# Inputs laid out ahead, h turned by halves, logits beside the shared expert, and an end in parts

**Trace summary.** How to read it: one execution, slowest core, us unless ns; L and a number is a source line. 1 busy time by engine, 2 the same in 40 slices (tenths; PEclk the granted TensorE clock), 3 DMA queues, 4 the chain that set the end, 5 groups by cost and what they waited for, 6 DMA issues and landing times.

```text
span 641.0 us, 9954 instructions
## 1 busy us (share of the span) xinstructions
PE 597.1 (93%) x3982; PEld 274.2 (43%) x3982; DVE 249.3 (39%) x666; ACT 132.8 (21%) x287; POOL 13.2 (2%) x40
## 2 busy tenths in 40 slices
PE   3999988999999997899898999999999999999975
PEld 2445556655544434344244344343434434343421
DVE  3899973255762313223314324233222313221222
ACT  4213655103222111012012022020202111110100
POOL 2000012000000000000000000000000000000000
PEclk9999999999999998899988999999999999999998
DMA  9936382994199999999999999799999999999892
GB/s 239 313 94 259 85 194 74 413 422 153 42 365 413 425 423 375 421 433 418 431 413 431 427 422 423 324 434 415 425 428 421 429 420 429 418 431 423 360 391 68
DMA packets 38270, 223.15 MB, mean 348 GB/s; under 512 B 15264, under 2 KB 15296, under 8 KB 21312
## 3 DMA queue, kind: packets, MB, share of 16 engines
q1 hardware_dynamic: 37376, 222.22, 86.5%
q10 hardware_dynamic: 848, 0.29, 0.2%
HBM read 220.27 MB, written 1.05 MB: 345 GB/s over the span
## 4 chain that ended last, share of the span: by engine, by line
PE 87%; DMA 6%; DVE 2%; ACT 2%; issue 1%; SPq 0%; ACTq 0%; POOL 0%; DVEq 0%
PE bank L641 84%; DMA ring<-in_e_w 5%; PE bank L1018 2%; DMA ring<-in_d_skip 1%; DVE ring L1367 1%; ACT reg_c L1129 0%; PE bank L1045 0%; DVE acc L1367 0%; ACT reg_ab L1129 0%; DVE side L1367 0%; PE bank L703 0%; SPq L348 0%; DVE wreg L1367 0%; ACT reg_d L1129 0%; ACT wreg L1129 0%
## 5 line engine op out<-in xcount | busy, mean ns | idle before, releaser
L641 PE MATMUL bank<-ring,wreg 128*32 128x512 f32 (+1 forms) x1312 | 257.4, 602 | 1.6 <-DMA ring<-in_e_w 1.2
L641 PE MATMUL bank<-wreg 128*32 128x512 f32 (+4 forms) x393 | 130.2, 590 | 2.2 <-DMA ring<-in_e_w 2.2
L641 PEld LDWEIGHTS bank<-ring,wreg 128*32 128x32 f32 (+1 forms) x1312 | 72.8, 120 | 108.8 <-issue 107.8
L641 PE MATMUL bank<-wreg,reg_ab 128*128 128x512 f32 (+2 forms) x256 | 92.4, 516 | 2.9 <-ACT reg_ab L1129 1.5
L641 PE MATMUL bank<-reg_ab,wreg 128*64 128x512 f32 (+2 forms) x208 | 79.4, 570 | 1.8 <-DMA ring<-in_e_w 1.0
L1367 DVE TENSOR_TENSOR acc<-acc,bank 128x512 f32<-128x512 f32 x68 | 46.7, 688 | 60.2 <-PE bank L641 59.2
L1367 DVE TENSOR_TENSOR wreg<-wreg,bank 128x256 f32<-128x256 f32 x28 | 11.8, 421 | 142.5 <-ACT wreg L1298 142.5
L641 PE MATMUL bank<-reg_d 128*128 128x512 f32 x136 | 63.2, 604 | 1.9 <-DVE reg_d L1807 1.9
L641 PEld LDWEIGHTS bank<-wreg,reg_ab 128*128 128x128 f32 x256 | 43.1, 190 | 45.3 <-issue 43.2
L1129 ACT ACTIVATE reg_d<-bank 128x512 f32<-128x512 f32 (+1 forms) x45 | 21.4, 477 | 194.6 <-PE bank L1045 100.0
L641 PEld LDWEIGHTS bank<-wreg 128*32 128x32 f32 (+4 forms) x393 | 35.7, 124 | 41.8 <-issue 41.7
(11 more groups left out here) (196 smaller groups left out, 365.6 us busy)
## 6 DMA issues: line engine op xcount, KB each, us to landing
ring<-in_e_w SPq DMA_DIRECT2D x40, 2048.0 KB, 16.7
ring<-in_e_w SPq DMA_DIRECT2D x48, 1024.0 KB, 14.2
wreg<-in_e_w SPq DMA_DIRECT2D x14, 2048.0 KB, 18.8
reg_ab<-in_e_w SPq DMA_DIRECT2D x9, 2048.0 KB, 14.5
wreg<-in_w_in SPq DMA_DIRECT2D x4, 2048.0 KB, 14.4
side<-in_e_w SPq DMA_DIRECT2D x8, 1024.0 KB, 15.1
wreg<-in_e_w SPq DMA_DIRECT2D x8, 1024.0 KB, 14.9
wreg<-in_w_out SPq DMA_DIRECT2D x1, 4096.0 KB, 12.7
```

The costliest lines, as they stand in the source:

```text
L641: return nc.tensor.matmul(out_, lhsT, rhs, start=start, stop=stop, **kw)
```

**Old kernel.**

| what | value |
| --- | --- |
| profiled execution | 642.71 us, span 641.0 us |
| busy: PE, DVE, ACT, POOL | 597.1, 249.3, 132.8, 13.2 us |
| 0 to 20 us: PE, DVE busy; DMA | 9.80, 8.00 us; 232 GB/s at a share of 0.96 |
| 20 to 40 us: PE, DVE busy; DMA | 18.58, 19.18 us; 281 GB/s at 0.87 |
| 40 to 60 us: PE, DVE busy; DMA | 19.90, 19.73 us; 212 GB/s at 0.55 |
| 60 to 80 us: PE, DVE busy; DMA | 18.59, 19.05 us; 67 GB/s at 0.30 |
| 80 to 100 us: PE, DVE busy; DMA | 15.42, 15.59 us; 203 GB/s at 0.76 |
| 120 to 140 us: PE, DVE busy; DMA | 19.12, 8.44 us; 425 GB/s at 1.00 |
| 160 to 180 us: PE, DVE busy; DMA | 19.65, 14.90 us; 112 GB/s at 0.30 |
| 200 to 220 us: PE, DVE busy; DMA | 20.00, 5.90 us; 425 GB/s at 1.01 |
| 630 to 641 us: PE, DVE busy; DMA | 4.58, 3.44 us; 98 GB/s at 0.34 |

**Computes.**

```python
hn = rms_norm(h, g_mix)                                  # (256, 1024)
u, q, k, v = split(hn @ w_in, 4)                         # 512 columns each
y_ssm = s5_mixer(u, lam_re, lam_im, b_re, b_im, c_re, c_im, d_skip, log_step, w_glu, b_glu)
    # 32 groups of 16 channels, 64 complex states; y = Re(C states) + d*u; gelu; y * sigmoid(y @ w_glu + b)
y_att = stick_breaking_attention(rms_norm(q, g_q), rms_norm(k, g_k), v)     # 8 heads of 64
h = h + concat(rms_norm(y_ssm, g_out_ssm), rms_norm(y_att, g_out_att)) @ w_out
ht = rms_norm(h, g_ffn)
scores = sigmoid(ht @ w_router)                          # 64 experts, 4 of 8 groups, top 8 of these
gate = top8 weights / their sum * 2.5
routed = sum over e of gate[:, e] * ((silu(ht @ e_w1[e]) * (ht @ e_w3[e])) @ e_w2[e])    # 1024 -> 256 -> 1024
out = h + routed + (silu(ht @ s_w1) * (ht @ s_w3)) @ s_w2                   # shared expert
```

**Patch.** The host lays out x three times (turned by chunks, rows by chunk, natural rows), the columns of w_in, the state-space parameters and the gains, and the expert weights. The turns of x, the parameters and C on TensorE, and the way of the token norms through DRAM, are gone; GpSimd copies the natural order out of the chunk order. State products, the projection of v and sums of squares (matmuls with one column) are put between other matmuls. h is turned by 128 tokens between output matmuls and the router's logits lie beside the shared expert. The last loads, the last down products and the store are split by halves.

```diff
@@ SyncE: loads
-            for q in range(4):
-                sp.dma_start(acc[32 * q:32 * q + 32, :], xv[q]).then_inc(S["x_in"], 16)
-            wi = I["w_in"].rearrange("o (p k) (n c) -> n (o p) k c", k=KT, n=4)
-            sp.dma_start(w_in[:, 0], wi[0]).then_inc(S["wu_in"], 16)
...
+            sp.dma_start(xT, I["x_turned"].rearrange("p (k t) -> p k t", k=KT)).then_inc(S["xT_in"], 16)
+            wi = I["w_in"].rearrange("n p (k c) -> n p k c", k=KT)
+            sp.dma_start(w_in[:, 0, 0:KT // 2], wi[0, :, 0:KT // 2]).then_inc(S["wu_lo"], 16)
+            sp.dma_start(w_in[:, 0, KT // 2:KT], wi[0, :, KT // 2:KT]).then_inc(S["wu_hi"], 16)
+            sp.dma_start(bc_in, I["bc"]).then_inc(S["bc_in"], 16)
+            sp.dma_start(acc[:, :], I["x_chunks"]).then_inc(S["x_in"], 16)
+            sp.dma_start(x_nat, I["x_rows"]).then_inc(S["nat_in"], 16)
             for n in (1, 2, 3):
                 sp.dma_start(w_in[:, n], wi[n]).then_inc(S[("", "wq_in", "wk_in", "wv_in")[n]], 16)
...
+            def load_last(experts_of, before):
+                for part in range(2):
+                    for p in range(NPAIR):
+                        if part == 0:
+                            sp.wait_ge(S["up_done"], before * NPAIR + (p + 1))
+                        for e in (2 * p, 2 * p + 1):
+                            s, w = HOME13[e], slice(2048 * part, 2048 * part + 2048)
+                            sp.dma_start(room13[s][:, w], w13v[bass.ds(experts_of[e], 1)].rearrange("o p w -> (o p) w")[:, w]).then_inc(
+                                S["last13_in"] if part == 0 else w13_in[s], 16)
+                sp.wait_ge(S["down_done"], before * 2 + 2)
+                for hf in range(2):
+                    for e in range(EB):
+                        s, w = HOME2[e], slice(1024 * hf, 1024 * hf + 1024)
+                        sp.dma_start(room2[s][:, w], w2v[bass.ds(experts_of[e], 1)].rearrange("o p w -> (o p) w")[:, w]).then_inc(
+                            S["last_in"] if hf == 0 else w2_in[s], 16)
...
             sp.wait_ge(S["ops_done"], 4)
             load13(6, EB)
+            sp.dma_start(room13[5][:, 0:2048], w13v[EB + 2, :, 0:2048]).then_inc(S["fifth_in"], 16)
             sp.wait_ge(S["sh_up"], 2)
             load13(4, EB + 1)
-            sp.dma_start(room13[5][:, 0:2048], w13v[EB + 2, :, 0:2048]).then_inc(S["fifth_in"], 16)
@@ GpSimd
+            for k in range(KT):
+                pool.wait_ge(S["xC_odd"] if k % 2 else S["xC_even"], k // 2 + 1)
+                nc.gpsimd.tensor_copy(chunked(hnT[:, k, :]),
+                                      hnC[:, k, :].rearrange("p (a q c) -> p a q c", a=2, q=4)).then_inc(S["xT_ready"], 1)
@@ TensorE: attention
-            project_v(1)
+            project_v(1, range(0, 4))
...
             for m in range(NH // 2):
                 add_logs(2 * m)
-                if m == 3:
-                    s5_output_pair(0)
+                if m == 1:
+                    project_v(1, range(4, KT))
+                if m >= 2:
+                    s5_output_pair(m - 2)
                 add_logs(2 * m + 1)
...
-            s5_output_pair(1)
             s5_output_pair(2)
@@ TensorE: sums of squares, one pair behind each k of project_attention(0) and of project_state(0, 0)
+            def sums_of_squares(sq, col, m):
+                for a in range(2):
+                    last = mm(ps[7][:, col + a:col + a + 1], sq[:, m, 128 * a:128 * a + 128], ones_col, m == 0 and a == 0, m == 3 and a == 1,
+                              skip_group_check=True)
@@ TensorE: h
+            project_state(0, 0)
+            project_state(0, 1)
+            project_state(1, 0)
+            turn_h(0)
+            project_state(1, 1)
+            pe.wait_ge(S["wr_in"], 16)
+            pe.wait_ge(S["h_part"], 1)
+            router_logits(0)
+            turn_h(1)
+            pe.wait_ge(S["sh_in"], 32)
+            shared_up(0, range(0, 2))
+            router_logits(1)
+            shared_up(0, range(2, KT))
             shared_up(1, range(0, 2))
@@ TensorE: the last batch (down_and_combine_last)
+                for hf in range(2):
+                    if hf == 0:
+                        pe.wait_ge(S["last_in"], 16 * EB)
+                    else:
+                        for e in range(EB):
+                            pe.wait_ge(arrived[e], landed[e])
+                    for j in range(2):
+                        for e in range(EB):
+                            last = mm(ps[y_bank(0) + hf][32 * e:32 * e + 32, :], actT[0][:, j, 32 * e:32 * e + 32],
+                                      w2[e][:, hf, j, :], j == 0, j == 1)
+                    last.then_inc(S["down_done"], 1)
+                for hf in range(2):
+                    pe.wait_ge(S["y_act"], it * 2 + (hf + 1))
+                    for a in range(2):
+                        mm(ps[y_bank(a) + hf][:, :], PT[:, a, :], y_s[:, 0, 512 * hf:512 * hf + 512]).then_inc(S["comb_mm"], 1)
@@ ScalarE: squares of the tokens, in chunk order and in natural order
+            for i, (arrived, rows, square) in enumerate((("x_in", acc, reg_b), ("nat_in", x_nat, x_nat))):
+                act.wait_ge(S[arrived], 16)
+                for a in range(2):
+                    nc.scalar.activation(square[:, D * a:D * a + D], rows[:, D * a:D * a + D], ACT.Square,
+                                         accum_out=ssx[:, 2 * i + a:2 * i + a + 1]).then_inc(S["ssx_ready"], 1)
@@ VectorE: the rsqrt, now right ahead of the large products
-            dve.wait_ge(S["ssx_ready"], 2)
-            y = rsqrt_of_mean(ssx, 2, D)
-            nc.vector.tensor_copy(rsx, y).then_inc(S["rsx_ready"], 1)
...
+            dve.wait_ge(S["ssx_ready"], 4)
+            y = rsqrt_of_mean(ssx, 4, D)
+            nc.vector.tensor_copy(rsx4, y).then_inc(S["rsx_ready"], 1)
 
             products(EtV, Bbar, [w[:, L - 1::-1, :] for w in PW], L, False).then_inc(S["Et_ready"], 1)
@@ VectorE: h
+            add_state(0, 0)
+            add_state(0, 1).then_inc(S["h_ready"], 1)
+            scale_h(0)
+            dve.wait_ge(S["oa_added"], 2)
+            add_state(1, 0).then_inc(S["h_part"], 1)
+            turned_h(0)
+            add_state(1, 1).then_inc(S["h_ready"], 1)
+            turned_h(1)
+            scale_h(1)
@@ store
-            for q in range(4):
-                sp.dma_start(out_v[0, q], acc[32 * q:32 * q + 32, 0:D]).then_inc(S["out_done"], 16)
+            sp.dma_start(out_v[:, :, 0:512], accV[:, :, 0:512]).then_inc(S["out_done"], 16)
             sp.wait_ge(S["acc_added"], (x_before + (N_LAST + 2)) * 4)
...
+            sp.dma_start(out_v[0:64, :, 512:D], accV[0:64, :, 512:D]).then_inc(S["out_done"], 16)
```

More of the change, by code:

```diff
@@ L53 @@
 HOME13, HOME2 = (5, 0, 1, 2), (0, 1, 2, 3)
-assert N_FIRST == len(AT13) == len(AT2) and FIRST_PLAIN <= N_FIRST < N_NORMAL - 1
+assert N_LAST == 2 and N_FIRST == len(AT13) == len(AT2) and FIRST_PLAIN <= N_FIRST < N_NORMAL - 1
 def times(rooms, s):
@@ L134, in build @@
         negones = par(128)
[L135 to L141, removed]
+        xT = Em[:, 0:2048].rearrange("p (k t) -> p k t", k=KT)
+        x_nat = Em[:, 2048:4096]
         Kv = ring[0:H, 0:4096].rearrange("p (g n) -> p g n", g=G)
@@ L238, in build @@
         sm = lambda n: piece(small, "small", n)
-        g_mix, g_ffn = sm(KT), sm(KT)
-        gq, gk = sm(1), sm(1)
-        g_os, g_oa, b_glu = sm(4), sm(4), sm(4)
+        gains = sm(2 * KT + 14)
+        g_mix, g_ffn = gains[:, 0:KT], gains[:, KT:2 * KT]
+        g_os, g_oa, b_glu = (gains[:, 2 * KT + 4 * i:2 * KT + 4 * i + 4] for i in range(3))
+        gq, gk = gains[:, 2 * KT + 12:2 * KT + 13], gains[:, 2 * KT + 13:2 * KT + 14]
         ones_col = sm(1)
-        ssx, nm, ny, nt, nh = sm(2), sm(32), sm(32), sm(32), sm(32)
+        ssx, rsx4, nm, ny, nt, nh = sm(4), sm(4), sm(32), sm(32), sm(32), sm(32)
         ssqk = sm(32)
-        rsx, rs_nat = sm(2), sm(2)
+        rsx, rs_nat = rsx4[:, 0:2], rsx4[:, 2:4]
         sso = sm(4)
@@ L297, in y_bank @@
             return 2 + 2 * a
-        rs_dram = nc.dram_tensor("rs_tokens", [T], FP32).ap()
-        out_v = out.rearrange("o (c q a) d -> a q (o c) d", q=4, a=2)
+        out_v = out.rearrange("p (a d) -> p a d", a=2)
+        accV = acc.rearrange("p (a d) -> p a d", a=2)
         block = ctx.enter_context(nc.Block())
@@ L641, in mm @@
                 return nc.tensor.matmul(out_, lhsT, rhs, start=start, stop=stop, **kw)
[L644 to L664, removed]
             for a in range(2):
                 for k in range(KT):
+                    if a == 0:
+                        pe.wait_ge(S["xC_odd"] if k % 2 else S["xC_even"], k // 2 + 1)
+                        if k % (KT // 2) == 0:
+                            pe.wait_ge(S["wu_hi"] if k else S["wu_lo"], 16)
                     last = mm(ps[a][:, :], hnC[:, k, 128 * a:128 * a + 128], w_in[:, 0, k, :], k == 0, k == KT - 1)
                 last.then_inc(S["u_done"], 1)
[L670 to L676, removed]
```

(176 more changed lines are left out.)

141 lines of the change are left out of this document (48 added, 93 removed).

**After the run.** Run time went down by 0.87%.

The changed kernel took 639.89 us (median of 20 runs, 637.06 to 644.63) and the kernel before, in the same rounds, 645.41 us (20 runs, 641.84 to 653.4). The ratio is 0.9913, with a 95% interval of 0.9888 to 0.9938: faster, by 0.9%, and well short of the forecast 627 us. The profiled execution took 639.36 us with a span of 636.4 us, against 641.0 us of before.

What follows compares the result with a forecast made beforehand. VectorE bounds ahead of attention, then the arrival of x's natural rows; the expert stage is TensorE with loads close behind. 642.9 less 11.5 won ahead less 4 at the end gives about 627 us, range 620 to 635.

Steps and rivals of the forecast that it cites:

- the head: Ahead of attention, up to VectorE's large products: parameter chain and first projection start earlier, winning 6 to 6.5 us.
- attention, projection and routing: Middle stages: state matmuls, values and column sums fill TensorE pauses, 3 us; turning h by halves nets 2 us.
- the end: After the last load: half the 5.08 us down products and the 0.70 us copy no longer follow; 3.5 to 4 us.
- way to the other side: Late query weights and natural rows, state products blocking attention, finer last loads costing more: 646 us; 0.03 slower by over 1%.
- the natural rows of x the bound of the large products: In the head: natural rows land near 17 us behind some 5.8 MB; squares and rsqrt bring products to about 21.5.
- four strided scalings: VectorE work ahead of attention that the change removes; part of the 6 to 6.5 us forecast there.
- TensorE's pauses as free to be filled: Attention and output projection: spread state matmuls, values and column sums fill part of TensorE's pauses, 3 us.
- turning h by halves: Between last state product and logits: hides most of 3.5 us; with routing less hidden, 2 us.
- routing has less to hide behind: At the routing: less shared work covers it, so turning h by halves counts 2 us.
- full carry through the expert stage: Expert stage, TensorE with loads close behind: both start earlier by what is won ahead, so about 11.5 us carries through.

**Why the forecast was wrong.**

**What the gain consists of.** The kernel became 0.9% faster (639.89 us, ratio 0.9913, interval 0.9888 to 0.9938) because its stages ahead of the last batch of experts run earlier, by 6.36 us near the end of the last batch but one in the traces. The finer end added nothing: with the last batch put back whole, the kernel took 638.36 us (637.8 to 639.67), with a span of 636.2 us against 636.4 with it. The forecast was 627 us, range 620 to 635. Its direction held, and so did the gain ahead in kind. But the head, up to VectorE's large products, gave 2.0 of 6 to 6.5 us, attention, projection and routing gave 2.2 of 5, and the end cost time instead of giving 3.5 to 4.

**The end: the step that failed.** The forecast gave 3.5 to 4 us to down products, copies and stores by halves. Behind the last load they gave more, 4.6 us (10.7 us instead of 15.3). But the forecast took for granted that the last load lands earlier by what is won ahead. It landed at 625.71 us, before at 625.73, though the work ahead of it was 6.36 us early. The first halves of all four experts' up weights were queued ahead of all second halves, and the first halves of the second pair must wait for an up product that ends near 596 us. So the two second halves of the first pair, 2 MB, which could have gone at once, stood behind that wait. The DMA ran dry at about 590 us and moved 2 GB/s between 592 and 596 us, where before it had moved 442. The 2 MB at 420 GB/s are 5 us. With the same halves issued pair by pair, the last load landed at 620.46 instead of 625.71 us and the kernel took 633.16 us (632.94 to 637.78) with a span of 631.1: the 5.3 us that the order had cost. Counted from the start of the up products of the last pair of the last batch but one, the rest of the kernel took 45.9 us before the change, 47.7 after it, and 42.2 with the halves issued pair by pair. So the split itself is worth 3.7 us, as forecast, and as it was queued it cost 1.8. The forecast had named this as part of its way to the other side (finer loads that cost more than they hide), but had priced it at nothing in the sum.

**The head: 6 to 6.5 us forecast, 2.0 measured.** The forecast let the chain of VectorE work on the state-space parameters start at about 4 us and made the natural rows of x the bound of the large products. The rows were early enough (squared at 19.7 us). The first error was the start: the parameter table, a transfer of 24 KB, was issued at 1.25 us from ScalarE's queue and released its readers only at 8.96 us, as bulk loads were issued beside it; before, the parameters released theirs at 7.95. So the first projection on TensorE started at 11.32 us, not near 7. With the table alone put first in SyncE's queue, it was there by 2.77 us and the large products started at 22.10 instead of 25.96 us: 5.9 us ahead of the kernel before, so the rest of the forecast's head was nearly right. The Trainium skill ("DMA: Bandwidth & Descriptors", section "Issuing engines are not separate DMA queues") says that transfers issued by different engines run on the same 16 DMA engines and interleave. These two traces agree: the table took 7.7 us from issue to landing beside the bulk, under 2 us ahead of it, and the gains, which stayed on ScalarE's queue, took 5.5 us beside the bulk and 2.1 when the bulk was issued 0.46 us later.

**A cost that the forecast did not see.** The forecast counted four strided scalings taken from VectorE and no price for GpSimd doing the copies of the natural token order instead. A scaling of 16 columns on VectorE began at 13.72 us and took 2.13 us instead of 0.17, ending with GpSimd's eighth copy (11.33 to 15.82 us). With the copies on ScalarE it took 0.17 us, and the products started at 23.82 us. The Trainium skill ("SBUF — State Buffer", section "Who interferes with whom") states that some VectorE instructions, tensor_scalar among them, can take a pair of ports that VectorE shares with GpSimd, and that whichever comes second then blocks fully. The 2.13 us agree with a block, but it lasted longer than the one copy under way: a copy is recorded at 0.65 to 0.80 us, and the scaling ended only with the last of them.

**Attention: about 3 us forecast with the projection, 0.5 us measured in attention.** From the first clamp to the gated state output the lead grew from 2.06 to 2.56 us. The state products that were moved ahead of the later heads need the scan's result from VectorE, which was ready at 97.4 us: TensorE waited 0.7 us for it there, and then ran 19.23 us without a pause to the turns of the state output. Before the change it ran the same 19.23 us from 100.07 us, behind the scan's result and one mask, so the moved work shortened nothing behind the scan. The forecast took TensorE's pauses as free to be filled and did not ask when the filler is ready.

**The output projection and the routing: right in kind.** From the gate of the state output to the turns of the routing's positions the lead went from 2.56 to 4.24 us, 1.7 us, against 2 forecast for turning h by halves alone; what of it came from the column sums between wide products and what from the halves was not told apart. Attention, projection and routing together gave 2.2 us, against 5 forecast. As the forecast said, routing has less to hide behind: its chain on VectorE (151.62 to 162.08 us) now ends last there.

**A gain not forecast.** Between the routing and 588 us the lead grew by another 2.1 us. It stood at 4.23 us until an expert load that was issued at 240.19 us before and at 235.96 after, and grew by 2.46 us over this load and the 72 matmuls behind it, which these lines of the chains of waits show. Before:

```profile
240.19 16.40 DMA ring<-in_e_w
...
256.73 12.37 PE bank L641 x72
```

After:

```profile
235.96 15.59 DMA ring<-in_e_w
...
251.69 10.72 PE bank L647 x72
```

The load landed 0.81 us sooner after its issue. The matmuls took 1.65 us less: the granted clock was 1.00 after the change and, before it, 0.59 between 256 and 260 us, a mix of the 2.4 and 1.2 GHz levels, while the same 72 took 10.72 us in the trace of every changed kernel. That the loads were ahead (156 GB/s instead of 112 between 160 and 180 us) gave nothing up to there, as the lead did not grow. How much of the 2.1 us is the change's stays open. Two kernels that differ from the changed one only in the last batch were not equally far ahead near 588 us: 6.16 us with the loads pair by pair, 4.48 us with the batch put back whole. With the table first, a lead of 3.15 us over the changed kernel at the routing shrank to 0.93 us at 588 us, again at one load (0.93 us longer) and at a lower clock (1.41 us lost between 260 and 283 us); with the copies on ScalarE 2.20 us stayed 2.27. So the forecast's full carry through the expert stage held apart from the clock and the time of single loads, which moved the lead by up to 2.5 us from trace to trace.

**The three repairs together** (loads pair by pair, table first, copies on ScalarE) took 630.47 us, ratio 0.9801 (0.9752 to 0.985). The forecast of 627 us over 642.88 is 0.9753, so most of the missing time lies in these three places, by the centre of a wide interval.

**What to carry to other kernels.**

When a transfer is cut into parts, write the queue in order with the waits between its parts, and see that nothing that is free to go stands behind something that is not; a queue in order turns one wait into idle DMA for all that stands behind it. Put the small table that heads a long serial chain in front of the bulk. Before counting a pause as free, find out when the work that is to fill it has its operands.

**What the runs showed of the hardware.**

- GpSimd held up a VectorE scaling of 16 columns until a run of several GpSimd instructions had ended. Eight copies in a row made one scaling take 2.13 us instead of 0.17, although one copy is recorded at 0.65 to 0.80 us (4.49 us for the eight). With the parameter table first, the scaling that reads the table began at 2.77 us and took 2.39 us; in the kernel with all three edits it began at 2.60, took 2.55 us and ended at 5.15, while GpSimd's memset of 4096 columns ran from 1.47 us for 3.51 us and a short memset followed until 5.13 us.
- TensorE's granted clock fell after some pauses and not after others. After the change TensorE waited 2.49 us for the normed queries and keys; the 16 turns behind it took 3.58 us instead of 1.91, and the granted clock between 72 and 80 us was 0.79, a mix of the 2.4 and 1.2 GHz levels. With the copies on ScalarE there was no pause, and the turns took 1.91 us. It cost next to nothing here: VectorE was busy up to the first clamp, which kept its lead of 2.06 us. Later in the same trace TensorE resumed after pauses of 2.30 and 2.80 us (at 241.91 and 251.69 us) with a granted clock of 1.00, where the kernel before, after pauses of 2.30 and 2.20 us at the same two places, had 0.77 to 0.81 and 0.59.

```profile
72.93 3.58 PE L730 MATMUL bank<-ident,reg_ab 128*128 128x128 f32 x16 [2.49 <-DVE reg_ab L1374]
```
